# A transformer block with 32 experts: attention values by pairs of heads, earlier and finer first loads, output transposes inside other matrices, the last output in another bank

**Trace summary.** How to read it: one execution, slowest core, us unless ns; L and a number is a source line. 1 busy time by engine, 2 the same in 40 slices (tenths; PEclk the granted TensorE clock), 3 DMA queues, 4 the chain that set the end, 5 groups by cost and what they waited for, 6 DMA issues and landing times.

```text
span 1114.0 us, 12924 instructions
## 1 busy us (share of the span) xinstructions
PE 1037.9 (93%) x5144; PEld 487.6 (44%) x5144; DVE 315.1 (28%) x645; ACT 141.6 (13%) x244; POOL 15.9 (1%) x49
## 2 busy tenths in 40 slices
PE   8999999999999999989999999998989898989897
PEld 5888985443434343424343434342424242424222
DVE  5776533312121212121212121212122131312212
ACT  2266322100000000000000000000000000000001
POOL 1101000000000000000000000000000000000000
PEclk9999999999999999989999999999999999999999
DMA  8705949889999999999999999999999999999996
GB/s 329 275 18 207 343 171 393 354 363 430 429 426 429 428 429 428 428 417 403 431 429 427 429 428 429 428 428 429 428 429 428 429 428 429 428 429 428 429 427 249
DMA packets 46188, 432.25 MB, mean 388 GB/s; under 512 B 5169, under 2 KB 14418, under 8 KB 21330
## 3 DMA queue, kind: packets, MB, share of 16 engines
q1 hardware_dynamic: 46162, 431.90, 92.9%
HBM read 430.83 MB, written 1.05 MB: 388 GB/s over the span
## 4 chain that ended last, share of the span: by engine, by line
PE 65%; DMA 29%; ACT 2%; DVE 2%; issue 1%; SPq 1%; POOL 0%; ACTq 0%; DVEq 0%
DMA W<-in_expert_w 28%; PE bank L1005 23%; PE bank L1034 16%; PE bank L750 8%; PE bank L969 5%; PE bank L1066 3%; PE bank L902 2%; PE bank L780 1%; ACT W1B L670 1%; PE bank L726 1%; PE bank L894 1%; PE bank L791 1%; PE bank L800 1%; SPq L340 1%; PE bank L879 1%
## 5 line engine op out<-in xcount | busy, mean ns | idle before, releaser
L1034 PE MATMUL bank<-W,W1B 128*64 128x512 f32 x976 | 220.7, 602 | 31.7 <-ACT W1B L670 27.2
L1005 PE MATMUL bank<-W1B,HT 128*64 128x512 f32 x1024 | 226.0, 595 | 13.9 <-DMA W1B<-in_expert_w 13.9
L1005 PE MATMUL bank<-W,HT 128*64 128x512 f32 x1024 | 224.8, 595 | 4.8 <-DMA W<-in_expert_w 4.8
L1425 DVE TENSOR_SCALAR HT<-bank 128x512 f32<-128x512 f32 x32 | 22.1, 692 | 437.7 <-PE bank L1005 437.7
L1005 PEld LDWEIGHTS bank<-W1B,HT 128*64 128x64 f32 x1024 | 72.2, 137 | 159.3 <-issue 142.8
L1034 PEld LDWEIGHTS bank<-W,W1B 128*64 128x64 f32 x976 | 68.9, 138 | 166.5 <-issue 151.4
L1005 PEld LDWEIGHTS bank<-W,HT 128*64 128x64 f32 x1024 | 71.5, 137 | 149.8 <-issue 138.5
L665 ACT ACTIVATE YB<-HT 128x512 f32<-128x512 f32 x32 | 20.2, 631 | 559.8 <-DVE HT L1425 559.8
L1066 PE MATMUL bank<-OT,YB 128*128 128x512 f32 x128 | 58.7, 602 | 13.3 <-DVE OT L1444 13.3
L1444 DVE COPY OT<-bank 64x512 f32<-64x512 f32 x32 | 21.9, 683 | 167.7 <-PE bank L1034 167.7
L969 PEld LDWEIGHTS bank<-W1B,H 128*128 128x128 f32 x480 | 54.7, 192 | 12.2 <-issue 12.2
(11 more groups left out here) (213 smaller groups left out, 734.9 us busy)
## 6 DMA issues: line engine op xcount, KB each, us to landing
W<-in_expert_w SPq DMA_DIRECT2D x125, 2048.0 KB, 23.2
W1B<-in_expert_w SPq DMA_DIRECT2D x63, 2048.0 KB, 29.5
W<-in_w_in SPq DMA_DIRECT2D x8, 1024.0 KB, 11.9
W1B<-in_expert_w SPq DMA_DIRECT2D x5, 1024.0 KB, 12.2
W<-in_w_in SPq DMA_DIRECT2D x2, 2048.0 KB, 16.9
W<-in_w_o SPq DMA_DIRECT2D x2, 2048.0 KB, 12.5
W1B<-in_w_in SPq DMA_DIRECT2D x1, 2048.0 KB, 25.5
HELD_W<-in_expert_w SPq DMA_DIRECT2D x1, 2048.0 KB, 13.9
```

The source lines that it names most:

```text
L1005: last = pe.matmul(dst[g * CH:(g + 1) * CH, :], xT[:, k, a * CH:(a + 1) * CH], w1_of[a][:, k, at:at + 512], start=False, stop=True, skip_g ...
L1034: last = pe.matmul(YP[i * CH:(i + 1) * CH, :], actT[:, q, g * CH:(g + 1) * CH], src[:, k, 512 * i:512 * i + 512], start=False, stop=True, ...
L1425: dve.tensor_scalar(gate_sb, GATE[:, :], LIMIT, None, ALU.min).then_inc(gate_ready, 1)
```

**Old kernel.**

| what | value |
|---|---|
| time, median of 3 (lowest to highest) | 1115.42 us (1114.14 to 1116.61) |
| the profiled execution: time, span | 1116.11 us, 1114.0 us |
| PE busy, share of the span | 93% |
| VectorE, ScalarE, GpSimd busy | 28%, 13%, 1% |
| granted TensorE clock, mean | 0.996; slice 18 of 40 stands at 8 tenths |
| DMA busy share, slices 10 to 39 | 9 tenths in each |
| DMA rate, most of these slices | 427 to 431 GB/s; 417 in slice 18, 403 in slice 19 |
| moved | 432.25 MB, mean 388 GB/s |
| chain that ended last | PE 65%, DMA 29%, ACT 2%, DVE 2% |
| PE busy from 56 us to 168 us | 112 of 112 us |
| output of expert 31: first matrix starts, takes | 1097.57 us, 7.09 us |

**Task.**

```python
h = rms_norm(x, norm1_g)
c_q, c_kv, k_rope, u, c_gate, b_gate, g_a, g_b = split(h @ w_in)
y_a = dense_attention(q, k, v) @ w_o_mla            # 8 heads, q k 96 wide, v 64 wide
y_b = (b_gate * conv3(c_gate * u)) @ w_o_conv
x = x + (sigmoid(g_a) * y_a + sigmoid(g_b) * y_b) @ w_o
hf = rms_norm(x, norm2_g)
top_v, top_i = top_k(hf @ router_w + router_b, 4)
w = softmax(top_v)
for e in experts:                                   # its tokens xb, at most 64 in a pass
    gate, up = split(xb @ w1[e] + b1[e])
    gate, up = minimum(gate, 7), clip(up, -7, 7)
    y = ((up + 1) * gate * sigmoid(1.702 * gate)) @ w2[e] + b2[e]
    x[tokens] += w * y
```

**Change tried.** Attention: the value matrices of two heads are issued alternately, into the two halves of a bank, after both heads' probabilities are transposed. Loads: two loads of expert 0's weights are issued once all gates are multiplied, and a third ahead of the small router and bias loads; the first refill is split into two of one tile, each with a wait of its own; expert 3's fourth gate/up chunk goes ahead of expert 1's second output chunk. Experts: the transposes and the bias of each output (`begin_y`) stand in the middle of the gate/up matrix before it; the second gather stands ahead of the first pair's wait; the picks for a gather are built one step earlier. The last output is summed in the bank of the gates, from a transposed operand of its own, and begins inside the output before it. Waits on `o_mm` count pairs in place of heads.

```diff
-SPLIT = ((0, 1), (0, 3))
+SPLIT = ((0, 0), (0, 1), (0, 3))
...
+        last_actT = view(HT, 0, 4, P)
...
+        LAST_Y = GATE
...
                     sp.wait_ge(gate_mm, 3 * KT // 4)
                     first_w1(1, 4, 2)
+                    sp.wait_ge(gate_mm, KT)
+                    first_w1(0, 3, 1)
+                    first_w1(0, 4, 2)
                     sp.wait_ge(w1_used[1], KT // 2)
                     first_w1(1, 6, 2)
                     sp.wait_ge(y_mm, KT)
+                    first_w1(0, 6, 1)
                     sp.dma_start(rw_sb, rows(router_w[0])).then_inc(router_in, 16)
...
-                    first_w1(0, 3, 1)
-                    first_w1(0, 4, 2)
-                    first_w1(0, 6, 1)
                     load_w2(0, 0)
...
-                load_w1(1, 0)
-                load_w1(1, 1, range(0, 3))
+                if isinstance(c, int):
+                    for k in range(W1_TILES):
+                        sp.wait_ge(w1_used[0], KT + k + 1)
+                        sp.dma_start(w1_of[0][:, k, :], expert_w1[2, 0, :, k * 2 * FF:(k + 1) * 2 * FF]).then_inc(w1_in[0][0], 16)
+                    load_w1(1, 0, range(1, W1_CHUNKS))
+                else:
+                    load_w1(1, 0)
+                load_w1(1, 1)
                 load_w2(0, 1, range(1, W2_CHUNKS) if isinstance(c, int) else range(W2_CHUNKS))
-                load_w1(1, 1, range(3, 4))
...
-                act.wait_ge(o_mm, 2 * i + 2)
+                act.wait_ge(o_mm, i + 1)
                 act.activation(oT[:, i, :], bank[7][:, 0:SEQ], ACT.Copy).then_inc(oT_ready, 1)
...
                 act.wait_ge(p_tr, h + 1)
+                if h >= 2 and h % 2 == 0:
+
+                    act.wait_ge(o_mm, h // 2)
                 act.activation(prob_t[h % 2], bank[6][:, :].rearrange("p (k s) -> p k s", s=SEQ), ACT.Copy).then_inc(pT_ready, 1)
...
-            def expert_out(e, a):
+            def act_out(e, dst=actT):
                 act.wait_ge(act_tr, e + 1)
-                act.activation(actT, ATP[:, :].rearrange("p (j s) -> p j s", s=P), ACT.Copy).then_inc(actT_ready, 1)
+                act.activation(dst, ATP[:, :].rearrange("p (j s) -> p j s", s=P), ACT.Copy).then_inc(actT_ready, 1)
+
+            def y_out(e, a, src=YP):
                 act.wait_ge(w2_used, e * KT + 2 * KT)
-                act.activation(y_sb[a * CH:(a + 1) * CH, 1, :], YP[CH:P, :], ACT.Copy).then_inc(y_high, 1)
+                act.activation(y_sb[a * CH:(a + 1) * CH, 1, :], src[CH:P, :], ACT.Copy).then_inc(y_high, 1)
             def two_experts(j, c, last):
                 pair = j + PAIRS * c
+                act_out(pair * 2)
                 sigmoid(pair * 2 + 1)
-                expert_out(pair * 2, 0)
-                if not last:
-                    sigmoid(pair * 2 + 2)
+                if last:
+                    act_out(pair * 2 + 1, last_actT)
+                else:
+                    y_out(pair * 2, 0)
+                    act_out(pair * 2 + 1)
                 act.wait_ge(pickw_tr, pair + 1)
                 act.activation(comb, CTP[:, 0:SEQ].rearrange("p (t s) -> p t s", s=P), ACT.Copy).then_inc(comb_ready, 1)
-                expert_out(pair * 2 + 1, 1)
+                if last:
+                    y_out(pair * 2, 0)
+                else:
+                    sigmoid(pair * 2 + 2)
+                y_out(pair * 2 + 1, 1, LAST_Y if last else YP)
...
-            def head_out(h):
-                pe.wait_ge(pT_ready, h + 1)
-                if h >= 2 and h % 2 == 0:
-
-                    pe.wait_ge(oT_ready, h // 2)
+            def head_pair(i):
+
+                pe.wait_ge(pT_ready, 2 * i + 2)
+                if i >= 1:
+
+                    pe.wait_ge(oT_ready, i)
                 for k in range(TT):
-                    last = pe.matmul(bank[7][VH * (h % 2):VH * (h % 2) + VH, 0:SEQ], kvx[:, k, h, QK:KVX], prob_t[h % 2][:, k, :], start=(k == 0), stop=(k == TT - 1))
+                    for a in range(2):
+                        last = pe.matmul(bank[7][VH * a:VH * a + VH, 0:SEQ], kvx[:, k, 2 * i + a, QK:KVX], prob_t[a][:, k, :], start=(k == 0), stop=(k == TT - 1))
                 last.then_inc(o_mm, 1)
...
-                if h >= 1:
-                    head_out(h - 1)
-            head_out(HEADS - 1)
+                if h >= 2 and h % 2 == 0:
+                    head_pair(h // 2 - 1)
+            head_pair(HEADS // 2 - 1)
...
+            def gate_up(pair, a, biased=False, between=None):
...
                 for k in range(KT):
+                    if k == KT // 2 and between is not None:
+                        between()
...
                         i = k // W1_TILES
-                        pe.wait_ge(w1_in[a][i], pair * 16 + (32 if (a, i) in SPLIT else 16))
+                        pe.wait_ge(w1_in[a][i], pair * 16 + (32 if (a, i) in SPLIT and not (biased and i == 0) else 16))
...
-            def expert_y(j, a, c, tail=False):
-
-                pair = j + PAIRS * c
+            def begin_y(pair, a, dst=YP):
+
                 e = pair * 2 + a
+                if a == 0:
+                    pe.wait_ge(added, pair * 4 + 4)
                 pe.wait_ge(act_ready, e + 1)
                 for q in range(4):
                     last = pe.transpose(ATP[:, q * P:(q + 1) * P], up_sb[:, q * P:(q + 1) * P], ident[:, :])
                 last.then_inc(act_tr, 1)
+                if a == 1:
+                    pe.wait_ge(pickw_ready, pair + 1)
+                    for t in range(TT):
+                        last = pe.transpose(CTP[:, t * P:(t + 1) * P], pick_w[:, t, :], ident[:, :])
+                    last.then_inc(pickw_tr, 1)
+                    if dst is YP:
+                        pe.wait_ge(y_low, e)
+                        pe.wait_ge(y_high, e)
+                pe.matmul(dst[:, :], sel[a].bitcast(part32), b2_parts.bitcast(part32), start=True, stop=True)
+
+            def expert_y(j, a, c, tail=False, between=None):
+
+                pair = j + PAIRS * c
+                e = pair * 2 + a
                 first = isinstance(pair, int) and pair == 0
-                if a == 1:
-
-                    pe.wait_ge(y_low, e)
-                    pe.wait_ge(y_high, e)
-                pe.matmul(YP[:, :], sel[a].bitcast(part32), b2_parts.bitcast(part32), start=True, stop=True)
                 pe.wait_ge(actT_ready, e + 1)
                 for k in range(KT):
                     src = w2_last if tail else held_sb if first and a == 1 and k < W2_TILES else w2_sb
+                    if k == KT // 2 and between is not None:
+                        between()
                     if tail:
                         if k in TAIL:
                             pe.wait_ge(tail_in[TAIL.index(k)], c * 16 + 16)
@@ -1031,7 +1067,7 @@
                         pe.wait_ge(w2_in[k // W2_TILES], (j * 2 + a + (EXPERTS - 1) * c) * 16 + (0 if k == 0 and not first else 16))
                     g, q = divmod(k, 4)
                     for i in range(2):
-                        last = pe.matmul(YP[i * CH:(i + 1) * CH, :], actT[:, q, g * CH:(g + 1) * CH], src[:, k, 512 * i:512 * i + 512], start=False, stop=True, skip_group_check=True)
+                        last = pe.matmul((LAST_Y if tail else YP)[i * CH:(i + 1) * CH, :], (last_actT if tail else actT)[:, q, g * CH:(g + 1) * CH], src[:, k, 512 * i:512 * i + 512], start=False, stop=True, skip_group_check=True)
                     last.then_inc(w2_used, 1)
...
+                early = isinstance(pair, int) and pair == 0
+                if early:
+                    gather(2)
                 pe.wait_ge(up_ready, pair * 2 + 1)
-                gate_up(pair, 1)
+                gate_up(pair, 1, between=lambda: begin_y(pair, 0))
+                if not last and not early:
+
+                    gather(j + 2 + (PAIRS + 1) * c)
+
+                expert_y(j, 0, c, between=(lambda: begin_y(pair, 1, LAST_Y)) if last else None)
                 if not last:
-                    gather(pair + 2)
-
-                pe.wait_ge(added, pair * 4 + 4)
-                expert_y(j, 0, c)
-                if not last:
-
                     pe.wait_ge(up_ready, pair * 2 + 2)
-                    gate_up(pair + 1, 0)
-
-                pe.wait_ge(pickw_ready, pair + 1)
-                for t in range(TT):
-                    ins = pe.transpose(CTP[:, t * P:(t + 1) * P], pick_w[:, t, :], ident[:, :])
-                ins.then_inc(pickw_tr, 1)
+                    gate_up(pair + 1, 0, between=lambda: begin_y(pair, 1))
                 expert_y(j, 1, c, last)
...
             def two_experts(j, c, last):
                 pair = j + PAIRS * c
-                if not last:
-                    build_pick([ds(j * 2 + 2, 1), ds(j * 2 + 3, 1)])
                 for t in range(TT):
                     for a in range(2):
                         ins = dve.tensor_scalar(pick_w[:, t, a * CH:(a + 1) * CH], slots[:, :], rank[:, t, ds(j * 2 + a, 1)], wd[:, t, ds(j * 2 + a, 1)], ALU.is_equal, mult)
@@ -1454,10 +1485,11 @@
```

(20 more changed lines are left out.)

**Estimate beforehand.** The prediction took the DMA stream, never free from about 250 to 1,100 us, as the bound. Refill 1.7, attention 2.5, second hole 3.2 and end 0.4 us made 7.8 us less: 1107.6 us, range 1103 to 1112 us.

**Effect.** Change in run time: -0.44%.

| | before | after |
|---|---|---|
| time, median of 6 each | 1114.7 us | 1110.8 us (1108.71 to 1111.62) |
| ratio to before, 95% interval | | 0.9956 [0.9946, 0.9967] |
| profiled execution: span | 1114.0 us | 1108.7 us |
| PE busy, share | 93% | 94% |
| mean DMA rate | 388 GB/s | 390 GB/s |

The kernel is about 4.9 us faster by the ratio and 5.3 us by the spans. The two medians of the table lie only 3.9 us apart, but 23 further executions of the kernel before had a median of 1115.41 us, 4.6 us above the new kernel. The profiled execution of the kernel before (1116.11 us) is one of its longer ones.

What follows compares the result with a forecast made beforehand.

Steps and rivals of the forecast that it cites:

- the second hole: Near 240 us the DMA queue is dry until expert 0's second matrix is free; an earlier release and deeper queue save 3.2 us.
- One tile sooner: Near 204 us, issuing the first refill after one used tile instead of two starts it 1.7 us sooner.
- Some 2.5 us arrive: Attention values, two heads side by side: three pairs save 1 us each, the fourth loses it waiting for the last copy.
- Loading three tiles earlier buys nothing: Near 156 us, three earlier weight tiles gain nothing, since the queue runs dry again before 205 us.
- Less TensorE work per pair ends nothing sooner: Expert pairs, about 250 to 1,100 us: DMA is never free, 58.8 us of transfer per pair, so less PE work saves nothing.
- The end: Between the last two outputs: no wait for transposes, but weights still arrive late, so 0.4 of 1.6 us go.
- The rival, more dips of the clock: Denser PE work multiplies granted-clock dips, each about 2 us; five would give 1118 us; slower given 0.04.

**Why the prediction came out right in the total and wrong in several steps.**

The forecast was 1107.6 us (1103 to 1112); measured were 1110.8 us, by the ratio 4.9 us less than before where 7.8 us were expected. The expected 7.8 us were 1.7 for a refill one tile sooner, 2.5 for the attention, 3.2 for the second hole and 0.4 at the end. Of these the stream kept about 0.3, 0.1, 4.2 and 0.3 us: misses in both directions, so the total is in part luck.

**The main cause of the gain: the DMA stream of weights loses less at its start, above all near 240 us.** From about 250 us on the kernel is a stream of some 428 GB/s; before, it lost time near 204 us and near 240 us, because the queue was empty until TensorE had used a buffer. Against a full rate of 429 GB/s, the kernel before lost 4.1 us between 200 and 216 us (318 GB/s), 4.3 us between 236 and 256 us (337 GB/s) and 0.1 us to 300 us; after, it lost 3.8, 0.1 and 0.2 us. That is 4.4 us of the 4.9. The middle stretch, before and after (in all such rows the last three numbers are the granted TensorE clock, the busy share of the DMA engines and GB/s):

```profile
236.00:256.00 20.00, 19.55 (x91) 6.58 (x92) 4.03 (x7) 1.08 (x2) 0.00 (x0) 1.00 0.84 337
236.00:256.00 20.00, 20.00 (x95) 6.95 (x93) 4.03 (x10) 1.47 (x3) 0.00 (x0) 1.00 1.00 427
```

With the refill change alone taken out of the new kernel, it took 1114.08 us, 3.3 us more, though every pair of experts kept its fewer TensorE waits; 1.6 us of the gain by the ratio (0.9986) stayed. (Its profiled execution, among its fastest, was only 1.0 us longer.)

**One tile sooner: held for the issue, hardly for the stream.** 1.7 us were forecast for the refill after one tile in place of two; it was issued 1.83 us sooner (203.47 against 205.30 us). But from 200 to 216 us the rate rose only from 318 to 326 GB/s, worth 0.3 us. The 12.5 us from the first refill on, before and after:

```profile
205.30:217.80 12.50, 11.04 (x52) 3.57 (x50) 2.05 (x4) 0.63 (x1) 0.00 (x0) 1.00 0.93 372
203.47:215.97 12.50, 12.50 (x61) 4.33 (x58) 0.92 (x4) 0.00 (x0) 0.00 (x0) 1.00 0.90 326
```

The refill in single tiles ran thinner, 326 GB/s against 372 (346 to 358 GB/s in the four other kernels that have it), and gave back 1.3 us. The forecast put this at nothing.

**The second hole closes: held, but by two things together.** 3.2 us were forecast; the rate between 236 and 256 us rose from 337 to 427 GB/s, which is 4.2 us. The refill change alone gave only 2.5 us in all: its stream stayed thin, 393 GB/s there and 414 GB/s to 300 us, though the DMA engines were busy for 0.99 of both stretches. Its second release came 40.1 us after its first refill, and the 16 MiB then in the queue last 39.1 us at 429 GB/s; in the new kernel the release comes after 38.0 us. All the rest of the change without the refill left 382 GB/s.

**"Some 2.5 us arrive" from the attention: this step failed, first in size, then in its path.** The pairing itself works as foreseen. The timeline of the kernel after shows eight matrices of two heads in the time that four of one head took:

```profile
79.45 1.08 PE L822 MATMUL bank<-H,W1B 128*64 128x256 f32 x8
```

The Trainium skill, page "TensorEngine Tiling (Array Packing)", section "When to Use Tiling", names twofold column tiling for a stationary operand of 64 columns; this trace agrees, at 1.08 us for eight against 1.08 us for four. Four pairs each save about 1.0 us, 4.0 us together. But TensorE now arrives at its neighbours' work too soon. These are the places of the kernel after where it stands idle and did not before:

```profile
66.41 0.39 PE L770 MATMUL bank<-W_parts 128*128 128x256 f32 x1 [0.68 <-DVE W1B_parts L1174]
...
86.42 0.66 PE L878 MATMUL bank<-ident,H 128*128 128x128 f32 x4 [0.65 <-DVE H L1325]
...
95.17 1.08 PE L822 MATMUL bank<-H,W1B 128*64 128x256 f32 x8 [0.69 <-ACT H L609]
```

The last wait (0.69 us, for the copy of the last transposes) was in the forecast; 0.68 and 0.65 us for VectorE were not. A stage in which TensorE is busy without a hole need not have room for less work. 1.8 us were left at the projection, and what became of them is the next step. With the attention change alone the kernel took 1113.14 us, ratio 0.9981 [0.9972, 0.9990], about 2 us less; so this gain does reach the end when nothing stands in its path.

**"Loading three tiles earlier buys nothing": also wrong; it costs.** The forecast looked only at the later dry queue. 6 MiB of weights are now issued in the 6.5 us ahead of 0.9 MiB of router weights and biases. The first bias issue took 8.94 us instead of 0.73, the biases were split 8 us later, and VectorE, which works in program order, did the residual adds after that. TensorE stood 1.33 us and was 0.1 us ahead of the old kernel at the first expert, instead of 1.8. With the three loads put back behind the biases the same kernel took 1108.08 us (ratio 0.9940), 2.7 us less: the bias issue 0.73 us, no wait, the refill at 201.75 us. That this is 0.5 us from the forecast is again in part luck, as the other terms missed. With only the last of the three put back the wait was gone too, at an issue blocked for 4.86 us, but the time, 1110.01 us, shows no gain. The Trainium skill, page "DMA: Bandwidth & Descriptors", section "Queues, rings and completion order", says that each DMA engine takes the descriptors of one ring in their order; the trace agrees, as the 128 KB of the router, issued behind the large loads, landed after 14.7 us instead of 3.0, and the biases only at 177.8 us.

**Less TensorE work per pair ends nothing sooner: not refuted, but the moved transposes are not without effect.** With the transposes back ahead of every output the kernel took 1110.39 us against 1110.8, no difference that the intervals can tell. In the later pairs DMA is at 1.01 in both. The traces show parts that oppose each other: with the transposes moved, 427 GB/s instead of 415 from 256 to 300 us (1.2 us gained), but 326 instead of 341 GB/s from 200 to 216 us (0.6 us lost), and a lower clock, told below.

**The end: 0.4 us forecast, 0.3 us found.** The last output began 5.19 us sooner (1092.38 against 1097.57 us), and the loads ended 4.9 us sooner (1096.8 against 1101.7 us). It waits for its weights, as forecast:

```profile
1092.38 7.09 PE L1070 MATMUL bank<-W1B,HT 128*64 128x512 f32 x32 [1.34 <-DMA W1B<-in_expert_w]
```

A bank and an operand of its own turned most of a wait for ScalarE into a wait for DMA: between the last two outputs there are 1.34 us now and 1.6 us before.

**The rival, more dips of the clock, came in small.** It said that a denser TensorE would see the granted clock fall more often, at about 2 us each. The means of the two profiled executions, 0.995 and 0.996, hide that the new kernel has a second stretch at the lower of the two levels (1.2 instead of 2.4 GHz). Windows of the kernel after, then the second of them before and with the transposes put back ahead of the outputs:

```profile
410.00:430.00 20.00, 16.57 (x67) 5.21 (x64) 3.65 (x7) 1.47 (x3) 0.00 (x0) 0.91 1.01 430
470.00:500.00 30.00, 25.40 (x96) 8.07 (x92) 7.36 (x14) 1.22 (x2) 0.00 (x0) 0.89 1.00 418
...
470.00:500.00 30.00, 25.46 (x101) 8.79 (x99) 8.04 (x18) 2.10 (x4) 0.00 (x0) 0.89 1.00 417
...
470.00:500.00 30.00, 25.88 (x113) 9.09 (x111) 7.36 (x14) 2.10 (x4) 0.00 (x0) 1.00 1.01 428
```

The short stretch near 420 us cost the stream nothing (430 GB/s); the longer one cost 30 × (1 − 418/429) = 0.8 us, before as after. All four profiled kernels with the transposes moved have the stretch near 420 us, the four others do not, and with the transposes put back the mean clock of six executions was 0.9987 against 0.9958. So the denser work and the lower clock go together; that one causes the other was not tested.

What stays open: how much of the gain the early gather has by itself, as it was not tried alone; the sign of the small effect of the outputs (0.9963 against 0.9956); and why the refill in single tiles ran thinner in this kernel than in the others.

**What to carry to other kernels.**

In a kernel that ends in an unbroken DMA stream, find the last places where the queue runs dry or thin: only what comes before them, and what follows the last byte, can be won. Queue the loads behind the first refill deep enough to bridge the next release, and make that release come before they have drained: here 38.0 and 39.2 us were soon enough for 16 MiB, 40.1 us was not. A first refill in a smaller piece starts sooner, but look at its rate too. When a large load is moved forward, list the small loads behind it and who stands in program order behind their first use; where an engine is busy without a hole, ask whether its neighbours have room before counting on less work.

**What the runs showed that was not expected.**

An issue of a small DMA can hold the issuing engine: 8.94 us behind 6 MiB issued in the 6.5 us before it, 4.86 us behind 5 MiB issued in the 6.1 us before it, 0.73 us behind 2 MiB issued 5.7 us before it in the old kernel. The issues next in the program of the engine came after it: the second of the biases at 169.87 us instead of 163.06.

The start differs between executions of equal code. In the profile with only the last early load put back, TensorE waited for the small convolution weights, the 10 transposes behind them took 2.50 us instead of 1.38, and the whole kernel ran 2.2 us late up to the projection (162.26 against 160.0 us), though the code up to there is that of the kernel after:

```profile
7.03 0.31 PE L732 MATMUL bank<-ident,W1B 31*128 31x31 f32 x1 [0.67 <-DMA W1B<-in_conv_w]
```

With all three loads put back the same wait was 0.38 us, without such a shift. Distances inside a trace are therefore the better measure for effects below 2 us.

The spread of the times goes with the granted clock. Of 23 executions of the kernel before, the three with a mean of 1.000 took 1113.93 to 1114.62 us, the four at 0.995 took 1116.51 to 1116.95 us.
